# A ring of three split weight tiles instead of four, two more landing places, and the mean of squares one tile later

**Profile.** The page is one execution under the profiler, slowest core; times in us unless marked ns, Lnnn a source line. Parts: engine busy times, 40 slices in busy tenths (PEclk is TensorE's granted clock), DMA queues, the critical chain, the costliest instruction groups (busy, mean ns, idle before and its releaser), DMA issues.

```text
span 321.1 us, 3802 instructions; the slowest of 8 cores (313.7 to 321.1 us)
## 1 busy us (share of the span) xinstructions
PE 279.2 (87%) x1244; PEld 159.3 (50%) x1244; DVE 109.0 (34%) x149; ACT 114.8 (36%) x171; POOL 52.6 (16%) x65
## 2 busy tenths in 40 slices
PE   0399999999988799999799999998769999966673
PEld 0388848858765367776358864325223333311110
DVE  0596778549787740102407501121231000000002
ACT  1880659940526243414794057160011121000001
POOL 2147502025232701140400001200000000000000
PEclk9998899999999599999979999889799999999999
DMA  6999969119503777000699959999999999999991
GB/s 141 335 338 339 326 199 291 67 46 285 192 2 96 215 241 235 1 2 0 176 321 303 339 168 290 325 349 348 342 314 319 330 337 349 340 301 325 344 356 43
DMA packets 21763, 77.61 MB, mean 242 GB/s; under 512 B 2672, under 2 KB 2928, under 8 KB 21744
## 3 DMA queue, kind: packets, MB, share of 16 engines
q1 hardware_dynamic: 21744, 77.37, 74.8%
HBM read 77.10 MB, written 0.26 MB: 241 GB/s over the span
## 4 chain that ended last, share of the span: by engine, by line
PE 62%; DMA 14%; DVE 9%; issue 5%; ACT 4%; SPq 4%; DVEq 1%; ACTq 0%
PE pown L1107 20%; PE pacc L1084 10%; PE pacc L1086 9%; PE pacc L1085 9%; DMA raw<-in_wu 8%; DMA arena<-in_wu 6%; SPq L358 4%; PE pown L1142 2%; PE pacc L1219 1%; ACT whi L501 1%; PE pside L1232 1%; PE pacc L1208 1%; PE pc L1124 1%; PE pown L1097 1%; PE pside L1179 1%
## 5 line engine op out<-in xcount | busy, mean ns | idle before, releaser
L1084 PE MATMUL pacc<-hhi,whi 128*128 128x512 f32 x96 | 40.5, 422 | 13.0 <-DVE wlo L784 13.0
L1086 PE MATMUL pacc<-hhi,wlo 128*128 128x512 f32 x96 | 38.9, 405 | 0.0
L1085 PE MATMUL pacc<-hlo,whi 128*128 128x512 f32 x96 | 38.8, 405 | 0.0
L1084 PEld LDWEIGHTS pacc<-hhi,whi 128*128 128x128 f32 x96 | 19.1, 199 | 18.6 <-issue 15.0
L389 POOL TENSOR_TENSOR wlo<-raw,whi 128x1024 fp32r<-128x1024 f32 x9 | 21.4, 2380 | 36.1 <-ACT whi L501 36.1
L1084 PE MATMUL pacc<-whi,hhi 128*128 128x512 f32 x64 | 25.7, 401 | 0.0
L501 ACT ACTIVATE whi<-raw 128x1024 fp32r<-128x1024 f32 x19 | 20.0, 1050 | 15.4 <-DMA raw<-in_wu 13.3
L1085 PE MATMUL pacc<-wlo,hhi 128*128 128x512 f32 x64 | 25.0, 390 | 0.0
L1086 PE MATMUL pacc<-whi,hlo 128*128 128x512 f32 x64 | 25.0, 390 | 0.0
L1051 DVE TENSOR_TENSOR arena<-pacc,gains 128x512 f32<-128x512 f32 x1 | 0.7, 692 | 70.9 <-ACT arena L760 70.9
L784 DVE TENSOR_TENSOR wlo<-raw,whi 128x1024 fp32r<-128x1024 f32 x10 | 13.4, 1340 | 26.8 <-ACT whi L501 26.8
(11 more groups left out here) (214 smaller groups left out, 396.9 us busy)
## 6 DMA issues: line engine op xcount, KB each, us to landing
raw<-in_wu SPq DMA_DIRECT2D x74, 512.0 KB, 12.2
arena<-in_wu SPq DMA_DIRECT2D x35, 512.0 KB, 19.0
late<-in_wu SPq DMA_DIRECT2D x30, 512.0 KB, 17.9
arena<-in_xt SPq DMA_DIRECT2D x4, 512.0 KB, 9.9
gains<-in_gains SPq DMA_DIRECT2D x1, 768.0 KB, 14.2
arena<-in_rgw SPq DMA_DIRECT2D x1, 512.0 KB, 12.5
gates<-in_wu SPq DMA_DIRECT2D x1, 512.0 KB, 18.8
x_tok<-in_xo SPq DMA_DIRECT2D x1, 256.0 KB, 12.5
```

The source lines that it names most:

```text
L1084: mm(pacc[:, j], left[0], right[0], start=(k == 0), stop=False)
L1085: mm(pacc[:, j], left[0], right[1], start=False, stop=False)
L1086: last = mm(pacc[:, j], left[1], right[0], start=False, stop=(k == KT - 1))
```

**Starting point.**

| | before |
|---|---|
| time, median of 3 | 321.8 us (321.5 to 321.87) |
| profiled execution | 322.74 us, span 321.1 us (slowest core) |
| busy: TensorE, ScalarE, VectorE, GpSimd | 279.2, 114.8, 109.0, 52.6 us |
| HBM read | 77.10 MB, mean 241 GB/s |
| chain that ended last | TensorE 62%, DMA 14%, VectorE 9%, issue 5% |
| reciprocal of the row of roots (VectorE, L816, at 32.99 us) | 3.31 us |
| last low part of a tile in the first 60 us (VectorE, L784, at 59.71 us) | 1.20 us |

**Reference program.**

```python
h = rms_norm(x, ln_gains[l, 0])
proj = h @ w_in[l]                       # 1024 -> 8*512 + 3*1024
(rg_x, sb_q, sb_k, sb_v, hg_q, hg_f, hg_i, hg_g,
 gate_a, gate_b, gate_c) = jnp.split(proj, split_points, axis=-1)
y_a = rg_lru(causal_depthwise_conv(rg_x, ...), ...)
y_b = stick_breaking_attention(sb_q, sb_k, sb_v)
y_c = hgrn2_branch(hg_q, hg_f, hg_i, hg_g, lower_bounds[l], hgrn_norm[l])
merged = (sigmoid(gate_a) * (y_a @ w_branch[l, 0]) + sigmoid(gate_b) * (y_b @ w_branch[l, 1])
          + sigmoid(gate_c) * (y_c @ w_branch[l, 2]))
x = x + rms_norm(merged @ w_out[l], ln_gains[l, 1])
h2 = rms_norm(x, ln_gains[l, 2])
x = x + rms_norm(jnp.square(jax.nn.relu(h2 @ w_up[l])) @ w_down[l], ln_gains[l, 3])
```

**Patch.** The ring has three tiles instead of four. The memory set free becomes two more landing places: 13 instead of 11 in `raw`, one in the arena as before, and 12 instead of 14 in `late`. Each tile's split thereby moves one full unit later in the programs of ScalarE, VectorE and GpSimd. The sums of squares and their roots move from slot 2 to slot 3, and ScalarE starts with the table of exponentials instead of that of roots. VectorE's reading of the last F unit now follows the split and the reciprocals of slot 3.

```diff
--- before.py
+++ after.py
@@ -58,7 +58,7 @@
 K_ORDER = (0, 4, 1, 5, 2, 6, 3, 7)
 W_RG, W_SQ, W_SK, W_SV, W_HQ, W_F, W_I, W_G = range(8)
 TOKENS_ON_PARTITIONS = (W_I, W_SV)
-S_MEAN = 2
+S_MEAN = 3
 
 
 SLOTS = []
@@ -106,10 +106,10 @@
 BANK = {S_HQ: 0, S_GATE[0]: 1, S_GATE[1]: 1, S_SQ: 0, S_G: 0, S_GATE[2]: 1, S_GATE[3]: 1, S_GATE[4]: 0, S_GATE[5]: 0}
 
 WARM = 3
-RING = 4
-RAW_OWN = 11
+RING = 3
+RAW_OWN = 13
 RAW = RAW_OWN + 1
-RAW_HG, RAW_LATE, RAW_X, RAW_M = 6, 14, 6, 2
+RAW_HG, RAW_LATE, RAW_X, RAW_M = 6, 12, 6, 2
 JOINS = (RAW, RAW + RAW_HG, RAW + RAW_HG + RAW_LATE, RAW + RAW_HG + RAW_LATE + RAW_X)
 N_PLACES = JOINS[3] + RAW_M
 
@@ -162,16 +162,16 @@
 
 
         raw = sb("raw", [P, RAW_OWN, 1024])
-        late = sb("late", [P, 16, 1024])
-        late_at = nc.sbuf_base - 65536
+        late = sb("late", [P, 2 * RING + 8, 1024])
+        late_at = nc.sbuf_base - 4096 * (2 * RING + 8)
 
         def split_area(name, shape, at_byte):
             return nc.alloc_sbuf_tensor_at(name, shape, F32R, offset=late_at + at_byte)
 
         whi = split_area("whi", [P, RING, 1024], 0)
-        wlo = split_area("wlo", [P, RING, 1024], 16384)
-        hhi = split_area("hhi", [P, KT, S], 32768)
-        hlo = split_area("hlo", [P, KT, S], 49152)
+        wlo = split_area("wlo", [P, RING, 1024], 4096 * RING)
+        hhi = split_area("hhi", [P, KT, S], 8192 * RING)
+        hlo = split_area("hlo", [P, KT, S], 8192 * RING + 16384)
         hown = sb("hown", [P, KT, OWN])
 
         arena = sb("arena", [P, 18448])
@@ -501,21 +501,23 @@
                 mark(a_.activation(whi[:, F % RING], raw_tile(FULL_UNITS[F]), ACT.Copy), hi_act)
 
 
-            tables(SQRT_SET)
+            tables(EXP_LN_SET)
             act.wait_ge(par_in, 16)
             for q in range(KT // 2):
                 act.wait_ge(x_in[q], 16)
                 for k in (2 * q, 2 * q + 1):
                     mark(a_.activation(hhi[:, k], xin[:, k], ACT.Identity, scale=gain0[:, k:k + 1]), h_hi)
-                    if k % 2 == 0:
+                    if k % 2 == 0 and q < RING:
                         split_hi(q)
                 for k in (2 * q, 2 * q + 1):
                     mark(a_.activation(xsq[:, k], xin[:, k], ACT.Square), sq_done)
 
-            act.wait_ge(const_ready, 1)
-            act.wait_ge(ms_done, 1)
-            mark(a_.activation(rstd_row, pside[:], ACT.Sqrt, scale=1.0 / D, bias=epsb[:]), rs_ready)
-            mark(a_.activation(rstd_tok[:], pown[:, 1, 0:5], ACT.Sqrt, scale=1.0 / D, bias=epsb[:]), rs_ready)
+            def root_mean_squares():
+                tables(SQRT_SET)
+                act.wait_ge(const_ready, 1)
+                act.wait_ge(ms_done, 1)
+                mark(a_.activation(rstd_row, pside[:], ACT.Sqrt, scale=1.0 / D, bias=epsb[:]), rs_ready)
+                mark(a_.activation(rstd_tok[:], pown[:, 1, 0:5], ACT.Sqrt, scale=1.0 / D, bias=epsb[:]), rs_ready)
 
             def read_full(s):
 
@@ -608,6 +610,8 @@
                     softplus(S_SP.index(s))
                 for F in split_units(s):
                     split_hi(F)
+                if s == S_MEAN:
+                    root_mean_squares()
                 if s == 2:
                     tables(EXP_LN_SET)
                     step(a_.activation(ca, c_lam, ACT.Abs))
@@ -786,7 +790,6 @@
 
 
             dve.wait_ge(par_in, 16)
-            todo = list(range(RING))
 
             def add_square(k):
                 dve.wait_ge(sq_done, k + 1)
@@ -799,7 +802,8 @@
                 mark(v.scalar_tensor_tensor(hlo[:, k], xin[:, k], gain0[:, k:k + 1], hhi[:, k].bitcast(F32),
                                             ALU.mult, ALU.subtract), h_lo)
                 if k % 2 == 0:
-                    split_lo(todo.pop(0))
+                    if k // 2 < RING:
+                        split_lo(k // 2)
                 elif k >= 3:
                     if k > 3:
                         add_square(k - 3)
@@ -811,9 +815,6 @@
                                xsq[:, 0:1, PREV:S].to_broadcast((P, 2, OWN))), sq_added)
             mark(v.tensor_tensor(hown[:], xin[:, :, PREV:S], gain0.unsqueeze(2).to_broadcast((P, KT, OWN)),
                                  ALU.mult), own_ready)
-            dve.wait_ge(rs_ready, 2)
-            mark(v.reciprocal(rstd_tok[:], rstd_tok[:]), rstd_ready)
-            mark(v.reciprocal(rstd_row, rstd_row), rstd_ready)
             step(v.memset(rg_xp[:, :, 0:3], 0.0))
 
             def read_full(s):
@@ -883,9 +884,6 @@
 
             MIDDLE = [r for r in range(1, 7) if S_LEVEL[r] in S_LEVEL[r + 1:]]
             for s in range(S_TAIL):
-
-                if s == S_F + 3:
-                    read_full(s)
                 if s and SLOTS[s - 1][:2] == ("full", W_SK) and SLOTS[s - 1][4] == 3:
                     read_full(s - 1)
                 for r in range(7):
@@ -912,6 +910,11 @@
                     softplus_rest(S_SP.index(s))
                 for F in split_units(s):
                     split_lo(F)
+                if s == S_MEAN:
+                    dve.wait_ge(rs_ready, 2)
+                    mark(v.reciprocal(rstd_tok[:], rstd_tok[:]), rstd_ready)
+                    mark(v.reciprocal(rstd_row, rstd_row), rstd_ready)
+                    read_full(S_F + 3)
 
 
                 if s == 4:
```

**Outcome.** The edit cost 1.0% of the run time.

| | before | after |
|---|---|---|
| time, median of 4 | 321.84 us (321.5 to 322.96) | 325.38 us (325.0 to 326.25) |
| ratio after to before | | 1.0104, 95% interval 1.007 to 1.0139 |
| profiled execution, span of the slowest core | 322.74 us, 321.1 us | 325.64 us, 322.8 us |
| mean span of the eight cores | 317.1 us | 320.6 us |

A forecast was written before the change was run, and what follows sets the result against it. TensorE, with VectorE in the middle, was taken to bound the kernel up to about 187 us, then the weight stream. Level chain 4.2 plus roots 0.9 minus landing places 3.1 gave +2.0 us: 323.8 us, range 321.0 to 326.8.

The forecast's parts named there:

- TensorE stalls about 5 us for tile 8: HGRN2 value projection: tile 8's low part, behind the RG wait and scans, ends near 77.1 us; TensorE wanted it at 72.12.
- The level chain of HGRN2 moves 4.2 us: First level product to VectorE's merge at 84.67 us: only 0.8 us in hand, so the chain moves about 4.2 us.
- the clock: After the stall for tile 8: a lower granted clock would lengthen the time further; no size given.
- The other splits trade places and come to about nothing: Splits other than tile 8's, one slot later: they trade places within the chain, at about nothing.
- busy throughout: Behind the level chain, up to 187 us: TensorE is busy throughout, so nothing gives the delay back.
- The roots of the mean squares, one slot later, cost at most 0.9 us: End of tile 3: the 3.31 us reciprocal starts less than 0.9 us ahead of it, adding up to 0.9 us.
- The two more landing places give 3.1 us: Weight stream at the end: two units, 1.05 MB, fetched ahead at 340 GB/s, about -3.1 us.
- The sum: Whole kernel: 4.2 + 0.9 - 3.1 = +2.0 us, so 323.8 us.
- The strongest case against: Level chain: VectorE's gaps swallow the stall and the two units in hand remain, 318.7 us; faster was given 0.15.

**Why the prediction came out right in the sum and was off in its terms.**

I had forecast 323.8 us, in a range of 321.0 to 326.8, from a kernel that took 321.8 us; it took 325.38 us, and the interval of the ratio of 1.0104 (1.007 to 1.0139) leaves out 1. The direction and the main mechanism held; of the terms, two were mis-sized and one that was put at nothing was not. **The main cause is the order of two instructions.** With a ring of three split weight tiles, the low parts of tiles 8 and 9 (the first two of the HGRN2 value projection) come one slot later, and on VectorE and GpSimd that puts them behind work that waits for the end of the RG projection. Moving these two instructions forward again, and nothing else, took the changed kernel from a ratio of 1.0104 to one of 0.9836; moving them late in the kernel before, and nothing else, raised its time from 324.97 to 331.85 us.

- **TensorE stalls about 5 us for tile 8: held.** The wait is 5.20 us, on all eight cores. VectorE works its program in order: the high part of tile 8 was done at 66.5 us, and its low part began only at 77.93, behind the scans, while VectorE had sat idle for 6.18 us before 70.77, waiting for RG. The Trainium skill, "PSUM — Partial Sum Buffer", section "Engine vs sequencer instructions", calls the queues of VectorE and GpSimd strictly first in, first out; the trace agrees for VectorE, by the 11.4 us that the low part of tile 8 stood with its input ready.
- **The level chain of HGRN2 moves 4.2 us: mis-sized.** I took the stall less the 0.8 us in hand. On the profiled core VectorE's first merge of a level product moved by 9.1 us (84.67 to 93.77): 2.0 us because RG ended later, 5.2 us by the stall, and 2.5 us because the two tiles behind it ran partly at the lower clock (13.6 instead of 11.1 us), less what had been in hand. I had named the clock and left it out of the sum. From VectorE's reading of RG to the opening of the late places (those joined once the last full unit is used), the late low parts cost 8.0 us in the mean of the cores, of which some 5 us are waits of TensorE and some 3 us matmuls that took longer.
- **The other splits trade places and come to about nothing: this step failed, both ways.** Tile 9 had the same fault on GpSimd. With the low part of tile 8 alone put forward, TensorE waited 2.6 us for tile 9, and the ratio only came down to 1.0019. On the other hand, with both tiles forward the way from RG to the opening was 113.5 us, against 116.3 in the kernel before: without the stall, the order of the ring of three is 2.8 us quicker there. So the stretch grew by 8.0 - 2.8 = 5.2 us in the end, and my 4.2 us came near it by luck, because two errors nearly cancelled. Of the 2.8 us, 1.8 us are shorter waits of TensorE, most of them for VectorE's level products (4.8 us of waits in all with both tiles forward, 6.5 us in the kernel before, so TensorE was not quite "busy throughout" this stretch, as I had it); the rest are shorter matmul times. Why VectorE comes earlier there was not taken apart.
- **The roots of the mean squares, one slot later, cost at most 0.9 us: too small.** I had the 3.31 us reciprocal of the roots start ahead of the end of the last tile of F. On the profiled core it started 0.36 us behind it (39.58 against 39.22 us), and TensorE then waited for the reading of F on every core, 1.64 us in the mean, where it had not waited before. The reading of RG came 1.25 us later in the mean of the cores, and with the roots alone put back it came 1.26 us earlier and the time fell by 0.74%, 2.4 us, uncertain by 0.4%. The other kernels with late roots read RG at 69.3 to 69.8 us, those with early roots at 67.5 to 67.7 us, so 1.25 us is the low end of what the roots put ahead of RG.
- **The two more landing places give 3.1 us: held.** From the opening of the late places to the end it is 130.4 us instead of 133.3, 2.9 us less; without the two places the changed kernel was 1.05%, 3.4 us, slower (uncertain by 0.6%), with the opening unmoved.
- **The sum** in means of the cores: 1.25 (RG later) + 8.0 (late low parts) - 2.8 (the rest of the order) - 2.9 (places) = +3.5 us. The terms come from profiles of different occasions, between which the reading of RG alone varies by up to 1 us (68.75 and 69.3 to 69.8), so the close sum is no proof of each term to a tenth. The strongest case against, that VectorE's gaps in the level chain swallow the stall for 318.7 us, fell: the late places opened 6.4 us later.

**What to carry to other kernels.**

A shallower ring moves each producer's instruction in that engine's program, and what counts is the wait it lands behind: check for every tile whether a blocking read now stands between it and its user, on each engine by itself. Here two instructions put ahead of such waits turned a kernel 1.0% slower than its predecessor into one 1.6% faster (319.76 against 324.97 us), with the smaller ring and the larger landing area kept. When one such wait is removed, look for the next that it hid before taking the gain as final.

**What the runs showed of the hardware that was not expected.**

The stall's price was larger than its length; that the clock could fall I had said, not by how much. TensorE had been at a granted clock of 1.00 until the gap; after 5.20 us without a matmul the clock was 0.53 in 80 to 85 us, the first matmuls of tile 8 came every 0.43 us instead of 0.23, and two tiles took 2.5 us longer; in 70 to 85 us the granted clock was 0.77 to 0.89 on the eight cores, against 1.00 on all of them in the kernel before. The Trainium skill, "TensorE: Matmul & The Clock Gate", section "What's actually happening", describes a clock with two levels, 1.2 and 2.4 GHz, that falls to the lower one when TensorE is idle; the trace agrees, with a granted clock of 0.53 behind the gap and 0.43 against 0.23 us a matmul.
